# The second norm's row scaling: two multiplies on VectorE, or one on GpSimd and one in ScalarE's shift

## The chip, the cores and the metric

The kernel is one program on one core of a Trainium2 chip. The metric is the time of an execution on the device in microseconds (us); the time given for a kernel is the median of its runs. Engines are named as the profile names them: PE is TensorE (PEld its weight load), DVE is VectorE, ACT is ScalarE, POOL is GpSimd, SP is SyncE, which issues most DMAs.

## What is computed

One layer of a hybrid decoder runs for 512 prompt rows and 64 sample rows together, in fp32. The part that matters here lies between the attention half of the layer and the ConvFFN half:

```python
x = x + gt1 * mix
hn2 = _rmsnorm(x, g_norm2) * (1.0 + sc2) + sh2
u = hn2 @ w_up                       # 2048 -> 12288
```

with `_rmsnorm(x, g) = x * rsqrt(mean(x*x) + EPS) * g`. For the prompt there is one vector `sc2` and one `sh2`; for the samples there are eight of each.

## The kernel before, in words

Activations lie transposed: a channel is a row (a partition), a token is a column. `X` holds 16 tiles of 128 channels by 576 tokens (512 prompt, 64 samples). In this layout the reciprocal root `rs2` is one value for each column, the same in all partitions, so it is a full 128x576 tile; the factor `s2 = g_norm2 * (1 + sc2)` and the shift `sh2` (in `mod`, from column 48) are one value for each partition, for the prompt's columns.

Every fp32 product is made of three PE products of rounded parts (hi times hi, hi times lo, lo times hi), so each operand is split: ACT writes the rounded part ("hi"), DVE subtracts it from the value ("lo"). The up-projection goes further: it uses a seven-product scheme over 2x2 blocks (two halves of the channels, two halves of the tokens), which needs sums of blocks of the normed activations. So each pair of tiles `k` and `k + 8` passes through a buffer `ht[k % 3]` of 128 x 2 x 576, one of three, in these steps (KB = 8 pairs, k = 0 to 7):

- `scaled(k)` on DVE (line 2158, two instructions): `X * s2 * rs2` for the 512 prompt columns of both tiles. It counts `hp2_ready`. From k = 3 on it waits for `x3_ready` of pair k - 3, that is until its buffer is free.
- `shifted(k)` on ACT: adds the shift in place (line 1565, twice), copies the sample columns in (line 1569, twice), and writes two hi parts (lines 1572 and 1573).
- `parts_lo(k)` on DVE (lines 2164, 2165): the two lo parts.
- `parts_sums(k)` on DVE (lines 2171 to 2174): the block sums, in place; it counts `t_ready`.
- `sums_hi(k)` on ACT (line 1577): the hi parts of the four sums.
- `sums_lo(k)` on DVE (line 2178): their lo parts; it counts `x3_ready`, for which PE waits pair by pair (line 1141, products of line 1123) and which frees the buffer.

Each engine runs its instructions in the written order. DVE's order is: scaled(0), the samples' products (lines 2188, 2189), weight lo (2086), scaled(1), weight lo, and then for each k: parts_lo(k), sums_lo(k - 1), parts_sums(k), scaled(k + 2). ACT's order is shifted(0), and for each k: shifted(k + 1), sums_hi(k). POOL has nothing to do in this stretch: its queue stands between the last save of `X` to memory (line 2481) and the six stores of the recurrent state (from line 2502), which wait for copies that DVE makes after the loop. After the loop the up-projection's 48 tiles of weights follow, with PE as the engine that is hardly ever idle.

Of the kernel before, what the change touches and what calls it, by code (L numbers as in the profile page):

```python
# [17 lines left out]
ALU = mybir.AluOpType  # L18
ACT = mybir.ActivationFunctionType
# [4 lines left out]
SEQ = 512  # L24
# [8 lines left out]
KB = 8  # L33
# [197 lines left out]
def again(name, count):  # L231

    return count + SECOND_LIFE[name][1]
# [38 lines left out]
def build(nc, x_prompt, x_sample, c_prompt, c_sample, cache_k, cache_v, page_table,  # L272
# [10 lines left out]
    def sb(name, shape, dt=F32):  # L283
        return ctx.enter_context(nc.sbuf_tensor(name, shape, dt))

    def tmp(name, shape, dt=F32):
        return temps.enter_context(nc.sbuf_tensor(name, shape, dt))
# [3 lines left out]
    def sem(name):  # L291
        name = SECOND_LIFE.get(name, (name,))[0]
        if name not in names:
            names[name] = ctx.enter_context(nc.semaphore(name))
        return names[name]
# [4 lines left out]
    with ctx:  # L300
# [10 lines left out]
        X = sb("X", [P, KT, T])  # L311
# [6 lines left out]
        mod = sb("mod", [P, NM, CB])  # L318
# [85 lines left out]
        rs2 = tmp("rs2", [P, T])  # L404
        s2 = tmp("s2", [P, KT, CB])
# [13 lines left out]
        ht = [tmp(f"ht{i}", [P, 2, T]) for i in range(2)] + [ht2]  # L419
# [800 lines left out]
        def _(act):  # L1220
# [335 lines left out]
                               ps[:, (7, 6, 3)[q], :], ACT.Copy).then_inc(sem("cv_taken"), 1)  # L1556
            act.wait_ge(sem("x2_saved"), 16 * KT)
            act.wait_ge(sem("mod_turned"), 20)
            mtk = mt2[:, 0, :].rearrange("p (k n) -> p k n", n=SAMP)

            def shifted(k):
                h = ht[k % 3]
                act.wait_ge(sem("hp2_ready"), 2 * k + 2)
                for half, t in ((1, k), (0, k + KB)):
                    act.activation(h[:, half, 0:SEQ], h[:, half, 0:SEQ], ACT.Identity, bias=mod[:, 48 + t, 8:9])
                if k == 0:
                    act.wait_ge(sem("hs2_ready"), 1)
                for half, t in ((1, k), (0, k + KB)):
                    ins = act.activation(h[:, half, SEQ:T], mtk[:, t, :], ACT.Copy)
                ins.then_inc(sem("h_ready"), 1)  # L1570
                act.wait_ge(sem("h_ready"), again("h_ready", k + 1))
                act.activation(op0[:, k, 0, :], h[:, 1, 0:HALF], ACT.Copy)
                act.activation(ops[:, 4:6, k, 0, :], h[:, 0, :].rearrange("p (a n) -> p a n", a=2), ACT.Copy).then_inc(sem("x3_hi"), 1)

            def sums_hi(k):
                act.wait_ge(sem("t_ready"), again("t_ready", k + 1))
                act.activation(ops[:, 0:4, k, 0, :], ht[k % 3][:].rearrange("p b (a n) -> p (b a) n", a=2), ACT.Copy) \
                   .then_inc(sem("x3_hi"), 1)
            shifted(0)
            for k in range(KB):  # L1580
                if k + 1 < KB:
                    shifted(k + 1)
                sums_hi(k)
# [111 lines left out]
        def _(dve):  # L1695
# [8 lines left out]
            def take_mod(n, m0, bank, t):  # L1704

                dve.wait_ge(sem("mod_turned"), t + 1)
                dve.tensor_tensor(mod[:, m0:m0 + n, :], ps[:, bank, 448:448 + CB * n].rearrange("p (n c) -> p n c", c=CB),
                                  vec[:, m0:m0 + n].unsqueeze(2).to_broadcast([P, n, CB]), ALU.add) \
                   .then_inc(sem("mod_taken"), 1)
# [36 lines left out]
            def modulated(s_, t_, halves, rstd, m_shift, names4, lows=()):  # L1746

                hp_ready, hi_sem, hi_s, ready = (sem(n) for n in names4)

                def scaled(k):  # L1750
                    if k >= 2:
                        dve.wait_ge(ready, k - 1)
                    dve.scalar_tensor_tensor(halves[k % 2], X[:, k, 0:SEQ], s_[:, k, 8:9], rstd[:, 0:SEQ],
                                             ALU.mult, ALU.mult).then_inc(hp_ready, 1)
                scaled(0)
                for k in range(KT):
                    if k + 1 < KT:
                        scaled(k + 1)
                    if k in (2, 4, 6) and lows:
                        lo(lows, k // 2)  # L1760
                    if k == 0:
                        dve.wait_ge(hi_s, 1)
                        dve.tensor_tensor(act_lo[:, :, SEQ:T], t_.rearrange("p (k n) -> p k n", n=SAMP),
                                          act_hi[:, :, SEQ:T].bitcast(F32), ALU.subtract)
                    dve.wait_ge(hi_sem, k + 1)
                    dve.scalar_tensor_tensor(act_lo[:, k, 0:SEQ], halves[k % 2], mod[:, m_shift + k, 8:9],  # L1766
                                             act_hi[:, k, 0:SEQ].bitcast(F32), ALU.add, ALU.subtract).then_inc(ready, 1)
# [315 lines left out]
            def up_lo(j, jj, i):  # L2083
                dve.wait_ge(hi_done, operand(j, i) + 1)
                slot = (7 * jj + i) % SLOTS
                dve.tensor_tensor(w_lo[slot][:], weight(j, jj, i)[:], w_hi[slot][:].bitcast(F32), ALU.subtract).then_inc(lo_done, 1)  # L2086
# [64 lines left out]
            dve.wait_ge(sem("s2_ready"), 1)  # L2151
            ch.open()

            def scaled(k):
                if k >= 3:
                    dve.wait_ge(sem("x3_ready"), k - 2)
                for half, t in ((1, k), (0, k + KB)):
                    dve.scalar_tensor_tensor(ht[k % 3][:, half, 0:SEQ], X[:, t, 0:SEQ], s2[:, t, 8:9], rs2[:, 0:SEQ],
                                             ALU.mult, ALU.mult).then_inc(sem("hp2_ready"), 1)

            def parts_lo(k):
                h = ht[k % 3]
                dve.wait_ge(sem("x3_hi"), 1 if k == 0 else 2 * k)
                dve.tensor_tensor(op0[:, k, 1, :], h[:, 1, 0:HALF], op0[:, k, 0, :].bitcast(F32), ALU.subtract)
                dve.tensor_tensor(ops[:, 4:6, k, 1, :], h[:, 0, :].rearrange("p (a n) -> p a n", a=2),
                                  ops[:, 4:6, k, 0, :].bitcast(F32), ALU.subtract)

            def parts_sums(k):
                h = ht[k % 3]
                b11, b12, b21, b22 = h[:, 1, 0:HALF], h[:, 1, HALF:T], h[:, 0, 0:HALF], h[:, 0, HALF:T]  # L2170
                ch.step(dve.tensor_tensor(b11, b11, b12, ALU.subtract))
                ch.link(dve.tensor_tensor(b12, b22, b12, ALU.subtract))
                ch.link(dve.tensor_tensor(b22, b22, b11, ALU.add))
                dve.tensor_tensor(b21, b21, b22, ALU.subtract).then_inc(sem("t_ready"), 1)

            def sums_lo(k):
                dve.wait_ge(sem("x3_hi"), 2 * KB if k == KB - 1 else 2 * k + 3)
                dve.tensor_tensor(ops[:, 0:4, k, 1, :], ht[k % 3][:].rearrange("p b (a n) -> p (b a) n", a=2),  # L2178
                                  ops[:, 0:4, k, 0, :].bitcast(F32), ALU.subtract).then_inc(sem("x3_ready"), 1)
# [3 lines left out]
                                      s2[:, :, 0:NB].unsqueeze(3).to_broadcast(k4), ALU.mult))  # L2183
            up_sum(0, 0, 2)
            dve.wait_ge(sem("rs2_ready"), 2)
            scaled(0)
            s3 = mt2[:, 0, :].rearrange("p (k n) -> p k n", n=SAMP)
            ch.link(dve.tensor_tensor(s3, s3, rs2[:, SEQ:T].unsqueeze(1).to_broadcast([P, KT, SAMP]), ALU.mult))
            dve.tensor_tensor(s4, s4, mod[:, 48:48 + KT, 0:NB].unsqueeze(3).to_broadcast(k4), ALU.add).then_inc(sem("hs2_ready"), 1)
            dve.wait_ge(sem("hs2_ready"), 1)  # L2190
            up_lo(0, 0, 2)
            take_mod(6, M_OUT + 18, 4, 19)
            scaled(1)
            up_lo(0, 0, 3)
            dve.wait_ge(sem("x2_saved"), 16 * KT)
            dve.wait_ge(sem("ffn_state_turned"), 1)
            for k in range(KB):
                parts_lo(k)
                if k:
                    sums_lo(k - 1)  # L2200
                parts_sums(k)
                if k + 2 < KB:
                    scaled(k + 2)
            sums_lo(KB - 1)
            ch.close()
            dve.wait_ge(sem("lnew_turned"), again("lnew_turned", 1))
# [142 lines left out]
            for e in BY_DVE:  # L2349
                q, t = ENDS[e]  # L2350
# [5 lines left out]
        def _(pool):  # L2356
# [123 lines left out]
            def save_x(t):  # L2480
                pool.dma_start(x_save[:, bass.ds(T * t, T)], X[:, bass.ds(t, 1), :].rearrange("p a n -> p (a n)")) \
                    .then_inc(sem("x2_saved"), 16)
# [10 lines left out]
            for t in (KT - 2, KT - 1):  # L2493
                pool.wait_ge(sem("x2_ready"), t + 1)
                save_x(t)

            stored = sem("states_stored")
            pool.wait_ge(sem("lnew_taken"), 2)
            cl = lru_conv_prompt.rearrange("a b w (r c) -> (a b w r) c", c=P)
# [74 lines left out]
```

## Time and profile before

| | us |
|---|---|
| runs | 2991.23, 2991.69, 2986.03 |
| median | 2991.23 |
| span of the profiled execution | 2987.0 |
| PE busy in it | 2868.4 (96%) |
| DVE busy | 1763.6 (59%) |
| ACT busy | 1217.1 (41%) |
| POOL busy | 294.0 (10%) |

The span is from the first to the last instruction of one execution taken by the profiler; the page gives no other time for that execution, so what lies around its span is not separately known. The median of the runs is 4.2 us above the span, and the runs differ by 5.7 us among themselves. A busy share is an average over stages; the stage of the change is some 50 us of the 2987, from 1248.4 to 1297.9 us after the start.

### The profile page before, as it was taken

Reading aid. Unit: us, or ns where it says so; the run is one execution under the profiler, and the core shown is the slowest. Engines: PE = TensorE matmul, PEld = TensorE weight load, DVE = VectorE, ACT = ScalarE, POOL = GpSimd, SP = SyncE. Lnnn points to the kernel's source line nnn. Section 1 sums busy time; section 2 is a strip of 40 time slices with the busy share of each in tenths; the row PEclk is TensorE's granted clock in tenths of the full one; section 3 lists DMA queues with packets and bytes.
Section 4 is the critical chain, followed back from the end, with each engine's and each line's share of the span. In section 5 each row is a group of like instructions: output and inputs, shape, how many; then the busy total and the mean of one; then the engine's idle time right before and its main releaser. Section 6 shows DMA issues by size and latency. Waiting matters only on the chain.

```text
span 2987.0 us, 60886 instructions
## 1 busy us (share of the span) xinstructions
PE 2868.4 (96%) x24110; PEld 2717.9 (91%) x24110; DVE 1763.6 (59%) x2738; ACT 1217.1 (41%) x1481; POOL 294.0 (10%) x545
## 2 busy tenths in 40 slices
PE   6799999989999999779999999999999999999999
PEld 2499999868888899779999999999999999999999
DVE  0433343354544423598888888888888755555553
ACT  1444555554445311354444444444444422222222
POOL 0000000021222100011111111111111100000000
PEclk7899999999999999989999999999999999999999
DMA  9966555456777687323333333333333633333323
GB/s 335 342 168 172 162 165 162 130 176 195 234 214 224 201 236 217 99 84 115 111 99 112 110 105 109 106 113 109 99 114 111 201 107 106 105 108 103 108 80 107
DMA packets 608837, 444.53 MB, mean 149 GB/s; under 512 B 14553, under 2 KB 556111, under 8 KB 607453
## 3 DMA queue, kind: packets, MB, share of 16 engines
q1 hardware_dynamic: 584630, 353.39, 40.4%
q0 software_dynamic: 23904, 84.15, 8.8%
q10 hardware_dynamic: 144, 4.72, 0.4%
q8 instruction: 118, 1.93, 0.3%
q14 instruction: 41, 0.34, 0.0%
HBM read 408.14 MB, written 34.06 MB: 148 GB/s over the span
## 4 chain that ended last, share of the span: by engine, by line
PE 88%; DVE 5%; ACT 3%; DMA 2%; issue 1%; SPq 0%; POOL 0%; ACTq 0%; DVEq 0%; POOLq 0%
PE ps L722 42%; PE ps L1123 35%; PE ps L738 2%; DMA wide<-in_w_ada_dram 2%; PE ps L920 1%; PE ps L935 1%; PE ps L800 1%; PE ps L746 1%; PE ps L818 1%; PE ps L924 1%; PE ps L772 1%; PE ps L852 1%; PE ps L968 1%; ACT w_hi L1228 1%; DVE w_lo L1702 0%
## 5 line engine op out<-in xcount | busy, mean ns | idle before, releaser
L1123 PE MATMUL ps<-ops,w_hi 128*128 128x288 f32 x4608 | 919.7, 296 | 1.5 <-DVE w_lo L2086 1.5
L1123 PEld LDWEIGHTS ps<-ops,w_hi 128*128 128x128 f32 x4608 | 740.7, 189 | 1.8 <-DVE w_lo L2086 1.8
L1123 PE MATMUL ps<-ops,w_lo 128*128 128x288 f32 x2304 | 678.8, 295 | 0.0
L1702 DVE TENSOR_TENSOR w_lo<-raw,w_hi 128x1024 fp32r<-128x1024 f32 x240 | 293.9, 1225 | 640.7 <-ACT w_hi L1228 639.7
L722 PE MATMUL ps<-gs,w_hi 128*128 128x288 f32 x3072 | 533.8, 296 | 0.0
L1228 ACT ACTIVATE w_hi<-raw 128x1024 fp32r<-128x1024 f32 x240 | 253.7, 1057 | 669.6 <-PE ps L722 649.9
L722 PEld LDWEIGHTS ps<-gs,w_hi 128*128 128x128 f32 x3072 | 452.3, 189 | 0.0
L1123 PEld LDWEIGHTS ps<-ops,w_lo 128*128 128x128 f32 x2304 | 436.9, 190 | 0.0
L722 PE MATMUL ps<-act_hi,w_hi 128*128 128x288 f32 x1792 | 402.1, 306 | 20.9 <-DVE act_lo L1766 16.1
L722 PE MATMUL ps<-act_hi,w_lo 128*128 128x288 f32 x1792 | 384.4, 296 | 0.0
L722 PE MATMUL ps<-act_lo,w_hi 128*128 128x288 f32 x1792 | 384.2, 296 | 0.0
L722 PEld LDWEIGHTS ps<-act_hi,w_hi 128*128 128x128 f32 x1792 | 286.1, 190 | 47.9 <-issue 31.3
L722 PE MATMUL ps<-gs,w_lo 128*128 128x288 f32 x1536 | 328.9, 296 | 0.0
L722 PEld LDWEIGHTS ps<-act_lo,w_hi 128*128 128x128 f32 x1792 | 289.6, 189 | 0.0
L722 PEld LDWEIGHTS ps<-act_hi,w_lo 128*128 128x128 f32 x1792 | 289.3, 189 | 0.0
L1530 ACT ACTIVATE w_hi<-ax 128x1024 fp32r<-128x1024 f32 x144 | 152.8, 1061 | 260.2 <-PE ps L1123 254.6
L722 PEld LDWEIGHTS ps<-gs,w_lo 128*128 128x128 f32 x1536 | 247.5, 189 | 0.0
L2086 DVE TENSOR_TENSOR w_lo<-raw,w_hi 128x1024 fp32r<-128x1024 f32 x168 | 205.4, 1223 | 53.4 <-ACT w_hi L1530 53.4
L1530 ACT ACTIVATE w_hi<-raw 128x1024 fp32r<-128x1024 f32 x168 | 177.4, 1057 | 109.2 <-PE ps L1123 105.0
L2086 DVE TENSOR_TENSOR w_lo<-ax,w_hi 128x1024 fp32r<-128x1024 f32 x144 | 175.6, 1219 | 31.9 <-ACT w_hi L1530 31.9
L1123 PE MATMUL ps<-op,w_hi 128*128 128x288 f32 x768 | 157.2, 299 | 30.1 <-DVE ops L2178 30.1
L2222 DVE SCALAR_TENSOR_TENSOR uc<-up,vec,uc 128x592 f32<-128x592 f32 x192 | 159.8, 833 | 12.7 <-DVE uc L2222 6.3
(353 smaller groups left out, 3201.6 us busy)
## 6 DMA issues: line engine op xcount, KB each, us to landing
raw<-in_w_up_dram SPq DMA_DIRECT2D x120, 512.0 KB, 4.4
raw<-in_w_down_dram SPq DMA_DIRECT2D x128, 384.0 KB, 3.4
raw<-in_w_in_dram SPq DMA_DIRECT2D x80, 512.0 KB, 4.1
ada_q<-in_w_ada_dram SPq DMA_DIRECT2D x80, 512.0 KB, 5.5
wide<-in_w_ada_dram SPq DMA_DIRECT2D x32, 1024.0 KB, 10.7
page<-in_cache_k_dram POOLq DMA_DIRECT2D x64, 512.0 KB, 4.7
page<-in_cache_v_dram POOLq DMA_DIRECT2D x64, 512.0 KB, 4.6
ada_o<-in_w_ada_dram SPq DMA_DIRECT2D x48, 512.0 KB, 6.5
```

The source lines that it names most:

```text
L722: mm = pe.matmul(out[:, h, :], w[s][:, kk, :], x[:, row, h * HALF:(h + 1) * HALF], start=first and kk == kks[0] and w is w_hi and x is hi, ...
L738: mm = pe.matmul(ps[32 * j:32 * j + CW, bank, R0:R0 + P], cs[:, h * KB + kk, :], ring[:, slot, kk, :], start=False, stop=h == 1 and kk >= ...
L746: mm = pe.matmul(ps[:, bank, 448 + CB * j:448 + CB * (j + 1)], rows[:, j, :], sel[:], start=True, stop=True)
L772: mm = pe.matmul(ps[:, 1 + h, 0:HALF], neg_ones, sq[:, k % 2, h * HALF:(h + 1) * HALF], start=first, stop=last)
L800: mm = pe.matmul(ps[32 * j:32 * j + CW, bank, :], cs[:, WK * q + j, :], wide[:, (b + 4) % WIDE, j, :], start=q == 0, stop=q == 3, skip_gro ...
L818: pe.matmul(ps[:, b, c:c + QW[j]], kf[:, j * P:(j + 1) * P], qf[:, j * P:SEQ], start=True, stop=True)
L1123: mm = pe.matmul(ps[:, bank, 0:HALF], w[slot][:, kk, :], moving(i, kk, low), start=i not in ADDED and kk == 0 and w is w_hi and not low, s ...
L1228: act.activation(w_hi[s][:], raw[s][:], ACT.Copy).then_inc(hi_done, 1)
L1530: act.activation(w_hi[n % SLOTS if isinstance(n, int) else (7 * jj + i) % SLOTS][:], weight(j, jj, i)[:], ACT.Copy) \
L1702: dve.tensor_tensor(w_lo[s][:], raw[s][:], w_hi[s][:].bitcast(F32), ALU.subtract).then_inc(lo_done, 1)
L2086: dve.tensor_tensor(w_lo[slot][:], weight(j, jj, i)[:], w_hi[slot][:].bitcast(F32), ALU.subtract).then_inc(lo_done, 1)
L2222: dve.scalar_tensor_tensor(uc[which][:], up[which][:, w:w + SEQ + NB * 10], col, uc[which][:], ALU.mult, ALU.add).then_inc(done, 1)
```

## The change

The multiplication by `s2` and `rs2` is split. POOL takes `scaled`: it multiplies `X` by `rs2` (a tensor_tensor of two SBUF tiles instead of DVE's scalar_tensor_tensor), twice for each pair, into the same buffers and with the same count of `hp2_ready` and the same wait for `x3_ready`. ACT's shift, which was `h + shift`, becomes `h * s2 + shift`: the row's factor is given as the instruction's scale operand, beside its bias operand. DVE's `scaled` is gone from all its places. New waits: ACT waits once for `s2_ready`; POOL waits for `rs2_ready` and `sq2_used`, at k = 1 for `mod_turned`, at k = 2 for `ffn_state_turned` (the memory of the second and third buffer was used otherwise until then). POOL's new work stands after its last save of `X` and before the stores of the recurrent state.

```diff
             act.wait_ge(sem("x2_saved"), 16 * KT)
             act.wait_ge(sem("mod_turned"), 20)
+            act.wait_ge(sem("s2_ready"), 1)
...
                 for half, t in ((1, k), (0, k + KB)):
-                    act.activation(h[:, half, 0:SEQ], h[:, half, 0:SEQ], ACT.Identity, bias=mod[:, 48 + t, 8:9])
+                    act.activation(h[:, half, 0:SEQ], h[:, half, 0:SEQ], ACT.Identity, bias=mod[:, 48 + t, 8:9], scale=s2[:, t, 8:9])
...
-            def scaled(k):
-                if k >= 3:
-                    dve.wait_ge(sem("x3_ready"), k - 2)
-                for half, t in ((1, k), (0, k + KB)):
-                    dve.scalar_tensor_tensor(ht[k % 3][:, half, 0:SEQ], X[:, t, 0:SEQ], s2[:, t, 8:9], rs2[:, 0:SEQ],
-                                             ALU.mult, ALU.mult).then_inc(sem("hp2_ready"), 1)
...
             dve.wait_ge(sem("rs2_ready"), 2)
-            scaled(0)
...
-            scaled(1)
...
                 parts_sums(k)
-                if k + 2 < KB:
-                    scaled(k + 2)
...
+            def scaled(k):
+                if k == 1:
+                    pool.wait_ge(sem("mod_turned"), 20)
+                if k == 2:
+                    pool.wait_ge(sem("ffn_state_turned"), 1)
+                if k >= 3:
+                    pool.wait_ge(sem("x3_ready"), k - 2)
+                for half, t in ((1, k), (0, k + KB)):
+                    pool.tensor_tensor(ht[k % 3][:, half, 0:SEQ], X[:, t, 0:SEQ], rs2[:, 0:SEQ], ALU.mult).then_inc(sem("hp2_ready"), 1)
+            pool.wait_ge(sem("rs2_ready"), 2)
+            pool.wait_ge(sem("sq2_used"), 1)
+            for k in range(KB):
+                scaled(k)
```

## Rows read from the trace of the kernel before

**Rows 1.** Waits, 1248.4 to 1298: engine, line waited for: us, times, longest.
```profile
PE ps L1123 <- DVE ops L2178: 30.1, 8, 14.1
ACT ops L1577 <- DVE ht L2174: 12.5, 8, 3.1
```
**Rows 2.** Timeline of DVE, one turn: start, length, engine, line, operation.
```profile
1264.13 1.41 DVE L2158 SCALAR_TENSOR_TENSOR ht<-X,s,rs 128x512 f32<-128x512 f32 x2
1265.46 0.45 DVE L2164 TENSOR_TENSOR op<-ht,op 128x288 fp32r<-128x288 f32 x1
...
1269.49 1.41 DVE L2158 SCALAR_TENSOR_TENSOR ht<-X,s,rs 128x512 f32<-128x512 f32 x2
```
**Rows 3.** Timeline of ACT, the same turn.
```profile
1269.60 1.16 ACT L1577 ACTIVATE ops<-ht 128x1152 fp32r<-128x1152 f32 x1 [1.35 <-DVE ht L2174]
1270.93 1.33 ACT L1565 ACTIVATE ht<-ht,mod 128x512 f32<-128x512 f32 x2 [0.16 <-DVE ht L2158]
...
1272.93 0.67 ACT L1573 ACTIVATE ops<-ht 128x576 fp32r<-128x576 f32 x1
```
**Rows 4.** Timeline of DVE at the loop's end, where no scaling is left.
```profile
1292.21 1.36 DVE L2178 TENSOR_TENSOR ops<-ht,ops 128x1152 fp32r<-128x1152 f32 x1 [0.19 <-ACT ops L1577]
...
1296.52 1.36 DVE L2178 TENSOR_TENSOR ops<-ht,ops 128x1152 fp32r<-128x1152 f32 x1 [1.23 <-ACT ops L1577]
```
**Rows 5.** Timeline of ACT and DVE at the loop's start.
```profile
1248.45 1.41 DVE L2158 SCALAR_TENSOR_TENSOR ht<-X,s,rs 128x512 f32<-128x512 f32 x2 [2.29 <-ACT rs L1550]
1251.64 1.34 ACT L1565 ACTIVATE ht<-ht,mod 128x512 f32<-128x512 f32 x2
1253.65 0.67 ACT L1573 ACTIVATE ops<-ht 128x576 fp32r<-128x576 f32 x1
1256.02 0.45 DVE L2164 TENSOR_TENSOR op<-ht,op 128x288 fp32r<-128x288 f32 x1
```
**Rows 6.** Instructions of one line: count, ns least/median/most, first and last start, form.
```profile
L1565 ACT ACTIVATE ht<-ht,mod x16: 705/722/730, 1251.6 to 1287.6; 128x512 f32<-128x512 f32 x16
L1593 ACT ACTIVATE uc<-up,vec x96: 866/870/883, 1312.0 to 2357.4; 128x592 f32<-128x592 f32 x96
L2520 POOL COPY cv<-up x96: 208/530/1232, 1317.9 to 2362.7; 128x16 f32 x80, 128x16 f32<-128x16 f32 x16
```
**Rows 7.** POOL's groups before 600: count, busy us, mean ns, idle before.
```profile
L2402 POOL MEMSET X<- 128x1024 f32 x1 | 1.0, 957 | 0.1
L2365 POOL MEMSET cs<- 128x512 f32 x1 | 0.5, 519 | 0.0
```
**Rows 8.** Timeline in the up-projection, POOL beside DVE.
```profile
1515.75 0.21 POOL L2520 COPY cv<-up 128x16 f32 x1
1515.91 1.23 DVE L2086 TENSOR_TENSOR w_lo<-raw,w_hi 128x1024 fp32r<-128x1024 f32 x1 [0.45 <-ACT w_hi L1530]
...
1518.78 1.22 DVE L2103 TENSOR_TENSOR ax<-raw,ax 128x1024 f32<-128x1024 f32 x1
1519.03 1.02 POOL L2519 COPY cv<-up 128x2 f32 x1 [3.06 <-DVE uc L2222]
...
1519.92 1.22 DVE L2086 TENSOR_TENSOR w_lo<-raw,w_hi 128x1024 fp32r<-128x1024 f32 x1
1519.98 1.22 POOL L2520 COPY cv<-up 128x16 f32 x1
```
**Rows 9.** Timeline of PE and POOL ahead of the loop.
```profile
1243.93 0.54 POOL L2481 DMA_DIRECT2D x_save<-X  x1 [13.39 <-DVE X L2147]
1245.48 1.40 PE L746 MATMUL ps<-sel,mod_rows_o 128*128 128x10 f32 x12
1246.74 1.51 PE L1112 MATMUL ps<-ident,str_ 128*128 128x128 f32 x12
```
**Rows 10.** Stretches: us, busy (x) of PE, PEld, DVE, ACT, POOL; PEclk, DMA share, GB/s.
```profile
1262.00:1267.00 5.00, 3.22 (x12) 2.90 (x12) 4.93 (x10) 3.49 (x7) 0.00 (x0) 0.55 0.01 3
1267.00:1272.00 5.00, 1.89 (x12) 1.64 (x12) 4.93 (x10) 3.46 (x7) 0.00 (x0) 1.00 0.00 0
```

## The prediction

> **What bounds the kernel now.** I read the waits first, then the timelines of the engines, because over the whole span the busy shares only say that PE is nearly always busy. In the stretch of the change it is not: the waits show PE standing 30.1 us, in 8 waits, for the lo part of the sums that DVE writes last for each pair [rows 1]. So the end of this stage is set by whatever feeds PE here. DVE's timeline says which engine that is: one turn goes from one `scaled` to the next, 1264.13 to 1269.49, 5.36 us, with no idle time noted in between [rows 2]. ACT has room in the same turn: it stands 1.35 us for the sums and 0.16 us for `scaled` [rows 3]. POOL is idle. DVE is the bound of eight turns, and each us that DVE's path gains or loses in this loop shifts everything after it by as much: PE, the next weight loads and the stores all start from the loop's end.
>
> **What is removed.** The two instructions of `scaled` take 1265.46 - 1264.13 = 1.33 us of DVE's turn [rows 2], 0.67 us each, so 16 of them are 10.6 us. The turn without them is 5.36 - 1.33 = 4.03 us by instruction time. It can't quite be reached: `sums_lo(k)` needs ACT's sums, which start only when the block sums of k are made. At the end of the loop, where no scaling is left, one sees the turn as it then is: from one `sums_lo` at 1292.21 to the next at 1296.52, 4.31 us; the idle time noted is 0.19 us in the turn that still has the next `parts_lo` to run, 1.23 us in the last, which has none [rows 4]. Six turns (k = 0 to 5) have a `scaled` and would gain 5.36 - 4.31 = 1.05 each, 6.3 us. The two pairs ahead of the loop (2.66 us of DVE) gain less, because `parts_lo(0)` also waits for ACT's first hi parts: they end at 1253.65 + 0.67 = 1254.3 and DVE starts at 1256.02 [rows 5], so at most 1.6 us. Together 7.9 us if POOL's work costs nobody anything: that is the ceiling of the gain.
>
> **What is added on ACT.** The shift gets a second operand read per partition. The rows have such an instruction, line 1593, with scale and bias, 870 ns for 592 columns, beside 722 ns for 512 with a bias alone [rows 6]. ACT's price of a column follows from the hi parts, 1.16 us for 1152 and 0.67 us for 576 [rows 3], 0.85 ns; so 80 columns are 68 ns and the scale operand about 80 ns. Two per pair are 0.16 us of a turn in which ACT stands 1.51 us now. In a turn of 4.31 us ACT's 3.84 us (5.36 less 1.51) would become 4.0 and still fit. Cost nought; with that cover gone it would be 16 x 0.08 = 1.3 us.
>
> **The new waits.** `mod_turned` and `ffn_state_turned` are counted by PE's work that ends at 1246.9 and 1248.25, and POOL's last save is issued by 1244.5, all ahead of 1248.45, when DVE starts on the reciprocal root today [rows 5, 9]. `s2` is older than all of these; DVE waits for it before any of this today. So these cost nothing. Behind POOL's new work only the six stores of the recurrent state are queued, which wait for copies that DVE makes after the loop anyway. ACT waits behind POOL's pair as it waited behind DVE's. The chain round a buffer (x3_ready, POOL's pair, shift, sums, x3_ready) spans three turns, and a pair of 2.4 us or even 3 fits in it.
>
> **What is added on POOL, and what it does to DVE.** The trace has no POOL instruction that multiplies two tiles. The nearest rows are its memsets: 519 ns for 512 columns, 957 ns for 1024 [rows 7], so one stream costs 438 ns for 512 columns, 0.86 ns a column, and some 80 ns besides. A tensor_tensor moves three such streams. If the two reads share one path and the write runs beside them, it holds that path 2 x 438 = 0.88 us; if all three come one after the other, 1.31 us. I take 1.1, between them.
>
> That would be free if POOL worked beside DVE, but the rows speak against it. POOL's copy of 16 columns takes 0.21 us when DVE is idle (1515.75, DVE starts at 1515.91), and between 208 and 1232 ns over the 96 [rows 6, 8]. The long ones have DVE in a tensor_tensor of two SBUF tiles: the copy at 1519.03 ends at 1520.05, DVE's instruction at 1520.00; the copy at 1519.98 ends at 1521.20, DVE's next at 1521.14 [rows 8]. So a reading POOL instruction doesn't get through while DVE reads two tiles, and gets through at the border between two DVE instructions. Every DVE instruction of the loop reads two SBUF tiles. No row shows the reverse, DVE waiting for POOL, since POOL's copies of 2 to 16 columns are too short to be seen; the value from both sides is nothing, and the whole of POOL's hold. I take the whole: a path that POOL can't enter while DVE is on it is most simply one path with one user. The Trainium skill, SBUF — State Buffer, section Who interferes with whom, says just that: a VectorE instruction with two SBUF inputs and a GpSimd instruction that reads SBUF exclude each other, and whichever starts second is blocked for the whole of the first. The trace agrees for POOL blocked by DVE; the other direction no row here shows.
>
> With that, DVE's path pays for each of POOL's 16 instructions what it saved on its own, and more: 16 x (1.1 - 0.67) = +6.9 us. Seen by turns: 4.03 + 2 x 1.1 = 6.2 us instead of 5.36 in the five turns that hold a pair, and six of POOL's instructions among the four long DVE instructions ahead of `parts_lo(0)` and in the first turn. DVE's idle 0.28 us a turn is swallowed by POOL's share. With the ends, 16 x (0.88 - 0.67) = +3.4 and 16 x (1.31 - 0.67) = +10.2 us. The Trainium skill, GPSIMD Engine Reference, section 3.1, gives 4497 ns for a GpSimd add of 2048 columns; an estimate from that page, a quarter for 512, is 1.12 us, and the sum by it would be +7.2.
>
> One thing more at the end: PE's clock moves between its two levels in this stage. Two stretches with one group of 12 products each show what that costs: 3.22 us busy at a mean clock of 0.55, 1.89 us at 1.00 [rows 10], 1.3 us between 1.2 and 2.4 GHz. Only the last group, for k = 7, lies on the path. I put it at nothing, and 1.3 us into the upper end.
>
> **The rivals.**
> 1. *POOL waits for DVE, but DVE doesn't wait for POOL.* Then POOL's two instructions, each with up to one DVE instruction of waiting before it, take under 4 us of a 4.31 us turn, and the gain is the ceiling worked out above, 7.9 us, less what late pairs cost ACT: to 4 us if they take longer. 2991.2 - 7.9 = 2983.3, to 2987. For it: no row shows DVE lengthened by POOL. Against it: the sharp ends in [rows 8], which look like one lock. It decides from the point where DVE's own instruction keeps its length while POOL runs.
> 2. *The path is shared by the cycle.* POOL's hold of 0.88 us is then filled into cycles that DVE leaves, the gaps of about 0.07 us at each start and the 0.28 us wait a turn, and DVE's instructions lengthen by the rest. Of 1.75 us of POOL's reading in a turn some 0.75 is hidden: 4.31 - 0.28 + 1.0 = 5.0 us a turn against 5.36, about 2 us gained: 2989. Against it: a copy of two columns would then not wait a whole DVE instruction [rows 8].
> 3. *The shift becomes the bound* (the change doesn't free what it says): ACT at 4.0 us a turn is under DVE's 4.03 and under any turn with contention, so this adds at most the 1.3 us above, within the other cases.
>
> **How the numbers follow.** The sum is made on the profiled execution (span 2987.0); the median lies 4.2 us above it, and the runs spread by 5.7 us. I add the difference to the median: 2991.2 + 6.9 = 2998.1. DVE blocked in turn: 0.64; rival 1: 0.24; rival 2, with rival 3 in it: 0.12. The likeliest case's own range is 2991.2 + 3.4 to 2991.2 + 10.2 + 1.3, 2994.6 to 3002.7. Rival 1 holds more than 0.2, so the range reaches to it: 2983.5 to 3002.7. A difference of 0.2%, 6.0 us, is about what a measurement can tell from none. Of the first case about two thirds lie above +6.0 us (a hold over 1.04 us), 0.44 slower and 0.20 same; rival 1 gives 0.20 faster and 0.04 same; rival 2 0.02 faster and 0.10 same. So faster 0.22, same 0.34, slower 0.44.
>
> **What the profile after would show.** Right: POOL rows of line `scaled` of 1.2 us or more that end where DVE's begin; DVE's rows of 288 columns (0.45 us now) drawn out, or idle gaps of about 1 us before them, twice in a turn; the turn at about 6.2 us in the five turns with a pair; ACT's shift at about 0.80 us; PE's wait for line 2178 longer than 30.1 us. Wrong: DVE's rows unchanged and a turn near 4.3 us (rival 1), or all of DVE's rows a little longer and a turn near 5 (rival 2). A POOL multiply under 0.7 us would make even the first case a gain.

## The result, and the profile after

| | before | changed |
|---|---|---|
| median of 8 runs | 2992.19 us | 2999.14 us |
| lowest to highest | 2986.03 to 2995.52 | 2993.83 to 3001.56 |
| span of the profiled execution | 2987.0 | 2997.6 |

The ratio is 1.0026, with a 95% interval of 1.0017 to 1.0035: 7.8 us slower, 5.1 to 10.5. The forecast was 6.9 us, 2998.1. Of the profiled execution the changed kernel gives both numbers: it took 2999.08 us, 1.5 more than its span.

Lines have moved in the changed kernel: the shift is line 1566, the lo parts 2158 and 2159, the block sums 2165 to 2168, ScalarE's sums 1578, the lo part of the sums 2172, GpSimd's product 2495. The waits of the changed kernel between 1240 and 1310 us (engine, line waited for: us, times, longest):

```profile
PE ps L1123 <- DVE ops L2172: 35.0, 8, 16.5
ACT ops L1578 <- DVE ht L2168: 17.9, 8, 3.1
ACT ht L1566 <- POOL ht L2495: 2.9, 2, 1.7
DVE ops L2172 <- ACT ops L1578: 2.6, 8, 1.2
```

PE waits 35.0 us for DVE, where it waited 30.1 [rows 1], ACT waits longer for the block sums, and hardly for POOL. So DVE still sets the pace and is later. How, its timeline shows, one turn (start, length, engine, line, operation):

```profile
1264.39 1.36 DVE L2172 TENSOR_TENSOR ops<-ht,ops 128x1152 fp32r<-128x1152 f32 x1 [0.19 <-ACT ops L1578]
1265.67 0.45 DVE L2165 TENSOR_TENSOR ht<-ht 128x288 f32<-128x288 f32 x1
1266.04 1.56 DVE L2166 TENSOR_TENSOR ht<-ht 128x288 f32<-128x288 f32 x1
1267.63 1.44 DVE L2167 TENSOR_TENSOR ht<-ht 128x288 f32<-128x288 f32 x1
1269.11 0.46 DVE L2168 TENSOR_TENSOR ht<-ht 128x288 f32<-128x288 f32 x1
1269.48 0.45 DVE L2158 TENSOR_TENSOR op<-ht,op 128x288 fp32r<-128x288 f32 x1
1269.85 0.75 DVE L2159 TENSOR_TENSOR ops<-ht,ops 128x576 fp32r<-128x576 f32 x1
1270.79 1.36 DVE L2172 TENSOR_TENSOR ops<-ht,ops 128x1152 fp32r<-128x1152 f32 x1 [0.19 <-ACT ops L1578]
```

and POOL's and ACT's timelines beside it:

```profile
1249.28 12.22 POOL L2495 TENSOR_TENSOR ht<-X,rs 128x512 f32<-128x512 f32 x6 [4.03 <-ACT rs L1550]
1265.83 2.92 POOL L2495 TENSOR_TENSOR ht<-X,rs 128x512 f32<-128x512 f32 x2 [4.33 <-DVE ops L2172]
...
1270.67 1.50 ACT L1566 ACTIVATE ht<-ht,mod,s 128x512 f32<-128x512 f32 x2
```

A turn is now 1270.79 - 1264.39 = 6.40 us, where it was 5.36 [rows 2]. When `sums_lo` ends, a buffer is free, and POOL starts its pair (1265.83). As the lengths tell, its first product gets through behind the first block sum, its second behind the next. The two block sums that DVE starts meanwhile, lines 2166 and 2167, stand in the trace with 1.56 and 1.44 us instead of 0.45: an instruction of 0.45 us with 1.0 to 1.1 us of waiting inside it. The wait isn't shown as idle time of DVE, so its busy total even rises, from 1763.6 to 1770.6 us. The instructions ahead of the loop show the same on larger pieces: the sample shift and the two weight lo parts, of 1024 columns, took 2.20, 2.20 and 2.18 us instead of 1.22. The first and the last of them, the first lo part, and ACT's hi part that this one needs:

```profile
1250.49 2.20 DVE L2182 TENSOR_TENSOR mt<-mt,mod 128x1024 f32<-128x1024 f32 x1
...
1254.98 2.18 DVE L2087 TENSOR_TENSOR w_lo<-raw,w_hi 128x1024 fp32r<-128x1024 f32 x1
1257.22 1.40 DVE L2158 TENSOR_TENSOR op<-ht,op 128x288 fp32r<-128x288 f32 x1
```
```profile
1256.42 0.67 ACT L1574 ACTIVATE ops<-ht 128x576 fp32r<-128x576 f32 x1
```

For the experiments I count the stage from the end of the reciprocal root on ACT to the end of the last `sums_lo` on DVE. Before it is 1248.41 to 1297.88, 49.47 us; changed 1249.19 to 1306.33, 57.14 us, 7.67 us more. This is sharper than the whole time: what follows the stage took 1689.0 to 1689.5 us in eight of nine profiles (1691.3 in the changed kernel's, for which PE's clock accounts, see below), while the root ended anywhere from 1246.9 to 1253.9 us, so most of the spread of the times arises before the stage.

### The profile page after: what moved, and what is told of

The parts are those of the page before. It is cut to its first block, busy times and chain, and to the rows that moved or that the text cites. A ratio compares the mean times of both kernels' runs of the same rounds, so it can differ in the third digit from the quotient of the medians.

```text
span 2997.6 us, 60890 instructions
## 1 busy us (share of the span) xinstructions
PE 2875.2 (96%) x24110; PEld 2724.1 (91%) x24110; DVE 1770.6 (59%) x2722; ACT 1218.4 (41%) x1481; POOL 318.5 (11%) x561
## 4 chain that ended last, share of the span: by engine, by line
PE 88%; DVE 5%; ACT 3%; DMA 3%; issue 1%; SPq 0%; POOL 0%; ACTq 0%; DVEq 0%; POOLq 0%
PE ps L722 41%; PE ps L1123 35%; PE ps L738 2%; DMA wide<-in_w_ada_dram 2%; PE ps L920 1%; PE ps L935 1%; PE ps L800 1%; DMA ada_o<-in_w_ada_dram 1%; PE ps L746 1%; PE ps L818 1%; PE ps L924 1%; PE ps L772 1%; PE ps L852 1%; PE ps L968 1%; ACT w_hi L1228 1%
```

## The experiments

The theory: DVE and POOL exclude each other, one whole instruction at a time, while both read SBUF and DVE reads two tiles there; each of POOL's products costs DVE its hold. The price of 1.14 us in some of the expectations is what the stage's 7.67 us and the full 10.6 us of DVE's scaling give over 16 products. The first rival (A) is the handing over: late pairs, ACT's longer shift, the new waits.

**POOL fills instead of multiplying.**

```diff
-                    pool.tensor_tensor(ht[k % 3][:, half, 0:SEQ], X[:, t, 0:SEQ], rs2[:, 0:SEQ], ALU.mult).then_inc(sem("hp2_ready"), 1)
+                    pool.memset(ht[k % 3][:, half, 0:SEQ], 0.5).then_inc(sem("hp2_ready"), 1)
```

> The changed kernel, but GpSimd fills the buffers with a constant (it writes 512 columns and reads nothing) in place of multiplying, 16 times in the same places with the same counts and waits; so the scaling by the root is left out. The stage is counted from the end of the reciprocal root on ScalarE to the end of VectorE's last lo part of the sums: 49.5 us before, 57.1 us changed. Theory (one path: VectorE and GpSimd exclude each other while both read, for whole instructions): without a read VectorE is not held up, its block sums keep 0.45 us, the turn is 4.3 us, the stage 41 to 43 us, the time 7 to 8 us under before (ratio about 0.9975). Rival A (the loss comes from handing the work over: GpSimd's late pairs, ScalarE's longer shift, the new waits): all of that is still there, so the stage stays at or above 50 us. Rival B (any GpSimd instruction holds VectorE up, writes too): block sums drawn out by up to 0.5 us twice a turn, stage 48 to 49 us.

The stage took 41.85 us (1248.31 to 1290.16), the ratio to before is 0.9965 (0.9952 to 0.9978). The timelines of DVE and POOL in this kernel, one turn:

```profile
1262.92 1.36 DVE L2172 TENSOR_TENSOR ops<-ht,ops 128x1152 fp32r<-128x1152 f32 x1 [0.20 <-ACT ops L1578]
1264.20 0.45 DVE L2165 TENSOR_TENSOR ht<-ht 128x288 f32<-128x288 f32 x1
1264.57 0.45 DVE L2166 TENSOR_TENSOR ht<-ht 128x288 f32<-128x288 f32 x1
1265.05 0.46 DVE L2167 TENSOR_TENSOR ht<-ht 128x288 f32<-128x288 f32 x1
...
1267.23 1.36 DVE L2172 TENSOR_TENSOR ops<-ht,ops 128x1152 fp32r<-128x1152 f32 x1 [0.19 <-ACT ops L1578]
```
```profile
1264.34 0.99 POOL L2495 MEMSET ht<- 128x512 f32 x2 [3.32 <-DVE ops L2172]
```

POOL writes the same buffers at the same place in the turn (1264.34, right after `sums_lo`), and the block sums beside it keep 0.45 us; the turn is 4.31 us. The handing over and ACT's longer shift are in this kernel and cost nothing that shows. A fill is shorter than a product, so the pairs are less late here; but in the changed kernel's turns ACT doesn't wait for POOL at all, its 2.9 us are two waits for the first two pairs. So in the turns rival A is out.

At the loop's start lateness does count. Two of the rows above, in the filling kernel:

```profile
1249.61 1.22 DVE L2182 TENSOR_TENSOR mt<-mt,mod 128x1024 f32<-128x1024 f32 x1
...
1254.53 0.46 DVE L2158 TENSOR_TENSOR op<-ht,op 128x288 fp32r<-128x288 f32 x1 [1.18 <-ACT ops L1574]
```

From the root's end to the first lo part it takes 6.22 us here and 8.03 in the changed kernel, 1.81 more. There POOL's first six products, held up by DVE, take 12.22 us, and ACT's hi parts of the first pair end only at 1256.42 + 0.67 = 1257.09. DVE's holds alone and the late pair alone would have brought the first lo part to nearly the same time, so these 1.81 us belong to the clash, but not to DVE's hold alone.

The kernel also prices the reading: 57.14 - 41.85 = 15.3 us for 16 products, 0.96 us each in the stage. The hold itself is longer. DVE's drawn-out rows, each less the same row here, come to 6.0 us for the first six products and 10.4 us for the ten of the five turns: 16.4 us, 1.03 each. Some 1.2 us of this falls into the time in which DVE stands for ACT here (1.18 us at 1254.53).

**ACT's part alone.** ACT's scale operand stays, the product goes back to DVE's old places:

```diff
+            def scaled(k):
+                if k >= 3:
+                    dve.wait_ge(sem("x3_ready"), k - 2)
+                for half, t in ((1, k), (0, k + KB)):
+                    dve.tensor_tensor(ht[k % 3][:, half, 0:SEQ], X[:, t, 0:SEQ], rs2[:, 0:SEQ], ALU.mult).then_inc(sem("hp2_ready"), 1)
```

> ScalarE's part of the change alone: its shift takes the row's factor as scale operand, and VectorE multiplies X by the root in the old places, as a plain product of two tiles; GpSimd does nothing new. Theory: ScalarE's longer shift (0.80 instead of 0.72 us) is hidden, VectorE's product is shorter than the old instruction by 0.06 us (a product of 512 columns in the up-projection has 0.685 us against 0.744), 16 times: the stage 48 to 49 us against 49.5, the time the same as before within 0.1%. Rival A (the longer shift costs): 16 x 0.08 us = 1.3 us or more on the path, stage 50.5 to 51 us.

The stage took 48.50 us (1253.91 to 1302.41), 0.97 less than before; the ratio is 0.9996 (0.9987 to 1.0005), no difference that the times can tell. The groups of this kernel in the stage (count, shape | busy us, mean ns | idle before):

```profile
L1566 ACT ACTIVATE ht<-ht,mod,s 128x512 f32<-128x512 f32 x16 | 12.2, 807 | 0.5 <-DVE ht L2159 0.3
L2159 DVE TENSOR_TENSOR ht<-X,rs 128x512 f32<-128x512 f32 x16 | 10.3, 684 | 2.3 <-ACT rs L1550 2.3
```

ACT's shift is longer by 0.09 us and hidden; DVE's product is 0.06 us shorter than the old scalar_tensor_tensor of 0.744. This is the half of the change that is worth keeping, and by the stage 1 us is what it is worth.

**One tile of each pair on POOL.**

```diff
...
+                for half, t in ((0, k + KB),):
+                    dve.tensor_tensor(ht[k % 3][:, half, 0:SEQ], X[:, t, 0:SEQ], rs2[:, 0:SEQ], ALU.mult).then_inc(sem("hq2_ready"), 1)
...
-                for half, t in ((1, k), (0, k + KB)):
+                for half, t in ((1, k),):
                     pool.tensor_tensor(ht[k % 3][:, half, 0:SEQ], X[:, t, 0:SEQ], rs2[:, 0:SEQ], ALU.mult).then_inc(sem("hp2_ready"), 1)
```

> The change, but of each pair only one tile is multiplied by GpSimd and the other by VectorE in its old places. Theory (one path, each of GpSimd's products costs VectorE its whole hold of 1.14 us and saves VectorE's own): 8 x 1.14 + 8 x 0.61 - 16 x 0.67 = +3.3 us, stage 52 to 53.5 us; the loss is in proportion to the number of products on GpSimd. Rival A (a cost of handing over, once for each pair): the loss stays near 7 us, stage 56 to 57 us. Rival C (GpSimd's one product per turn fits into gaps): stage at or under 48 us.

The stage took 52.22 us (1246.95 to 1299.17), 2.75 more than before; the ratio is 1.0006 (0.9997 to 1.0016). DVE's timeline in this kernel, part of a turn:

```profile
1266.26 1.35 DVE L2179 TENSOR_TENSOR ops<-ht,ops 128x1152 fp32r<-128x1152 f32 x1
1267.53 0.45 DVE L2172 TENSOR_TENSOR ht<-ht 128x288 f32<-128x288 f32 x1
1267.90 1.55 DVE L2173 TENSOR_TENSOR ht<-ht 128x288 f32<-128x288 f32 x1
1269.48 0.46 DVE L2174 TENSOR_TENSOR ht<-ht 128x288 f32<-128x288 f32 x1
```

One product a turn draws out one block sum, by 1.10 us. The loss grows with the number of products, but not in proportion: 2.75 us for 8, 7.67 for 16. One reason is in the first row: with a product left on DVE, `sums_lo` (line 2179 here) starts without the 0.19 us of standing for ACT.

**Each product twice.** POOL makes each product, waits for its end, and makes it again.

```diff
+                    pool.tensor_tensor(ht[k % 3][:, half, 0:SEQ], X[:, t, 0:SEQ], rs2[:, 0:SEQ], ALU.mult).then_inc(sem("hq2_ready"), 1)
+                    pool.wait_ge(sem("hq2_ready"), again("hq2_ready", 2 * k + 2 - half))
                     pool.tensor_tensor(ht[k % 3][:, half, 0:SEQ], X[:, t, 0:SEQ], rs2[:, 0:SEQ], ALU.mult).then_inc(sem("hp2_ready"), 1)
```

> The changed kernel, but GpSimd makes each product twice (32 instead of 16, the second after the first's end). Theory: every further product holds VectorE for 1.14 us: 16 x 1.14 = 18 us more than the changed kernel, stage about 75 us, the span about 3016 us; a turn with a pair about 8.6 us. Rival A (cost of handing over only): the turn grows only where ScalarE waits for the pair; a pair of four products, 4.8 us, is above the 3.6 us that the chain round a buffer leaves, so 5 to 8 us more, stage 62 to 65 us.

The stage took 72.81 us (1250.47 to 1323.28), the span 3012.4: 15.7 us more than the changed kernel's stage for 16 more products, 0.98 us each. That is 2 us under the theory's figure. This kernel and the three after it have one execution each; I read their stages and rows, not their times. DVE's timeline, ahead of the loop and in a turn, and POOL's:

```profile
1262.96 0.79 DVE L2158 TENSOR_TENSOR op<-ht,op 128x288 fp32r<-128x288 f32 x1 [4.54 <-ACT ops L1574]
...
1278.58 1.54 DVE L2158 TENSOR_TENSOR op<-ht,op 128x288 fp32r<-128x288 f32 x1
...
1280.71 1.34 DVE L2172 TENSOR_TENSOR ops<-ht,ops 128x1152 fp32r<-128x1152 f32 x1
...
1288.87 1.35 DVE L2172 TENSOR_TENSOR ops<-ht,ops 128x1152 fp32r<-128x1152 f32 x1
```
```profile
1255.04 2.31 POOL L2495 TENSOR_TENSOR ht<-X,rs 128x512 f32<-128x512 f32 x1
...
1259.54 1.27 POOL L2495 TENSOR_TENSOR ht<-X,rs 128x512 f32<-128x512 f32 x1
```

The 2 us are missing in the turns. A turn is 1288.87 - 1280.71 = 8.16 us, not 8.6: the fourth hold falls on a lo part (1.54 us at 1278.58), and DVE no longer stands for ACT before `sums_lo`. The turn is the 4.03 us of DVE's own instructions and four holds of 1.03. Ahead of the loop the six further products cost 6.8 us up to the first `sums_lo`, 1.14 each, but there most of it is DVE's 4.54 us of standing for ACT, which waits for the late first pair. In that time POOL works alone, and a product takes 1.27 us; against DVE's instructions of 1024 columns it takes 2.31.

**The block sums' second operand from PSUM.**

```diff
-                ch.step(dve.tensor_tensor(b11, b11, b12, ALU.subtract))
-                ch.link(dve.tensor_tensor(b12, b22, b12, ALU.subtract))
+                other = ps[:, 7, 0:HALF]
+                ch.step(dve.tensor_tensor(b11, b11, other, ALU.subtract))
+                ch.link(dve.tensor_tensor(b12, b22, other, ALU.subtract))
...
```

> The changed kernel, but VectorE's four block sums of a pair take their second operand from PSUM (288 columns of a bank that nobody writes then), not from the buffer in SBUF; so the sums are not those of the scheme. Same count, same size, same order. Theory (it is the two SBUF inputs that exclude GpSimd's reading): the four sums keep 0.45 us while GpSimd multiplies beside them; GpSimd's pair of 2.1 us starts with them and only what is left after their 1.7 us meets the next lo parts: a turn of 4.6 to 5.0 us instead of 6.4, stage 47 to 50 us against 57.1 changed and 49.5 before. Rival (any VectorE work beside a reading GpSimd is held up): sums still drawn out to 1.5 us, turn 6.4, stage 57.

The stage took 48.50 us (1249.11 to 1297.61). DVE's and POOL's timelines in this kernel:

```profile
1268.13 1.34 DVE L2173 TENSOR_TENSOR ops<-ht,ops 128x1152 fp32r<-128x1152 f32 x1
1269.40 0.44 DVE L2166 TENSOR_TENSOR ht<-ht,ps 128x288 f32<-128x288 f32 x1
1269.76 0.44 DVE L2167 TENSOR_TENSOR ht<-ht,ps 128x288 f32<-128x288 f32 x1
1270.23 0.46 DVE L2168 TENSOR_TENSOR ht<-ht,ps 128x288 f32<-128x288 f32 x1
1270.72 0.46 DVE L2169 TENSOR_TENSOR ht<-ht,ps 128x288 f32<-128x288 f32 x1
1271.10 1.32 DVE L2158 TENSOR_TENSOR op<-ht,op 128x288 fp32r<-128x288 f32 x1
...
1273.01 1.34 DVE L2173 TENSOR_TENSOR ops<-ht,ops 128x1152 fp32r<-128x1152 f32 x1
```
```profile
1269.55 2.56 POOL L2496 TENSOR_TENSOR ht<-X,rs 128x512 f32<-128x512 f32 x2 [2.33 <-DVE ops L2173]
```

POOL multiplies from 1269.55 on, and the four sums run beside it at their own 0.44 to 0.46 us. The first instruction after them that reads two SBUF tiles again, the lo part at 1271.10, is held up by what is left of POOL's pair (1.32 us instead of 0.45). The turn is 4.88 us. So it is not POOL's presence but the pair of SBUF inputs on DVE that makes the clash.

**POOL copies.** It reads one tile instead of two.

```diff
+                    pool.tensor_copy(ht[k % 3][:, half, 0:SEQ], X[:, t, 0:SEQ]).then_inc(sem("hp2_ready"), 1)
```

> The changed kernel, but GpSimd copies X into the buffer (it reads one tile, not two) in place of multiplying; so the scaling by the root is left out. Theory (VectorE is held up as long as GpSimd's reading lasts): one stream of 512 columns, about 0.45 us by the fills' 0.44 us, in place of 1.04: a turn of about 5.2 us, stage 46.5 to 50 us. Rival (the hold is that of the whole GpSimd instruction, whatever it reads): above 0.52 us each and the more the longer the copy lasts, stage 50 to 57 us.

The stage took 46.33 us (1247.88 to 1294.21), just under the range that I gave; the turn 5.01 us. DVE's timeline:

```profile
1265.43 0.45 DVE L2165 TENSOR_TENSOR ht<-ht 128x288 f32<-128x288 f32 x1
1265.80 0.86 DVE L2166 TENSOR_TENSOR ht<-ht 128x288 f32<-128x288 f32 x1
1266.70 0.75 DVE L2167 TENSOR_TENSOR ht<-ht 128x288 f32<-128x288 f32 x1
```

The two sums are longer by 0.41 and 0.29 us, 0.35 in the mean: (5.01 - 4.31) / 2. A copy holds DVE a third as long as a product, not half; why not half, no run shows.

**Each product in two halves of 256 columns.**

```diff
+                    for c in (0, 256):
+                        pool.tensor_tensor(ht[k % 3][:, half, c:c + 256], X[:, t, c:c + 256], rs2[:, c:c + 256], ALU.mult).then_inc(sem("hp2_ready"), 1)
```

> The changed kernel, but each product of 512 columns is made as two of 256 on GpSimd (32 instructions, the same columns). Theory (the hold is in proportion to the columns read): each holds VectorE for about 0.5 us, up to four of VectorE's instructions a turn are drawn out by that, and the stage stays at 57 to 60 us. Rival (the hold is a price per GpSimd instruction): 16 further instructions of 1.04 us, stage up to 72 us.

The stage took 55.74 us (1249.78 to 1305.52), under the theory's 57 to 60 and 1.4 under the changed kernel. DVE's timeline, one turn:

```profile
1271.75 1.34 DVE L2172 TENSOR_TENSOR ops<-ht,ops 128x1152 fp32r<-128x1152 f32 x1
1273.02 0.44 DVE L2165 TENSOR_TENSOR ht<-ht 128x288 f32<-128x288 f32 x1
1273.39 0.99 DVE L2166 TENSOR_TENSOR ht<-ht 128x288 f32<-128x288 f32 x1
1274.42 0.88 DVE L2167 TENSOR_TENSOR ht<-ht 128x288 f32<-128x288 f32 x1
1275.34 0.88 DVE L2168 TENSOR_TENSOR ht<-ht 128x288 f32<-128x288 f32 x1
1276.14 0.98 DVE L2158 TENSOR_TENSOR op<-ht,op 128x288 fp32r<-128x288 f32 x1
...
1277.72 1.35 DVE L2172 TENSOR_TENSOR ops<-ht,ops 128x1152 fp32r<-128x1152 f32 x1
```

Four instructions are drawn out by 0.42 to 0.55 us each, 1.9 us together against 2.09 for two whole products: the hold goes with the columns, and no price per POOL instruction shows. The turn is 5.97 us, less than 6.40, and the 0.19 us for which DVE stood before `sums_lo` is gone. The last of the four holds falls on the lo part (line 2158), that is, into the time in which ACT makes the sums that `sums_lo` waits for; there the hold is paid out of a wait that was there anyway, as in the doubled kernel.

## Why the prediction was right, and where its sum was not

- **The bound.** Right: DVE sets the stage's pace, and what it gains or loses goes through to the end. The stages are 41.85, 49.47, 57.14 and 72.81 us in the filling, old, changed and doubled kernel, and the remainder behind them is the same 1689 us within half a us, but for 2 us more in the changed kernel's own profile, which are PE's clock (last point).
- **What is removed.** The ceiling was right: put at 7.9 us, where the filling kernel has 49.47 - 41.85 = 7.62, and its turn is the 4.31 us that the loop's end had shown [rows 4].
- **ACT's scale operand** was put at 80 ns and nought on the path. Measured: 800 ns in the changed kernel against 716, and ACT's part alone made the stage shorter, not longer.
- **The new waits** at nothing: right. POOL starts at 1249.28, 0.09 us after the root. ACT does wait 2.9 us for the first two pairs, which the prediction had not priced; DVE was held up by POOL so long there that it came to its first lo part only at 1257.22, 0.13 us after ACT's hi parts were done, so the two paths are nearly level.
- **The direction that no row showed.** The prediction took DVE as blocked for the whole of POOL's hold, and this is what the sums of 1.56 and 1.44 us show. The signs named beforehand are there: POOL's products of 1.4 to 2.3 us, two sums a turn drawn out, ACT's shift at 0.80 us, PE's wait at 35.0 us. The Trainium skill's rule (SBUF — State Buffer, Who interferes with whom), that the two contend when GpSimd reads SBUF and VectorE has two inputs there, is borne out here in both directions. POOL's fills hold nobody up (sums of 0.45 us), an operand in PSUM lifts the hold (0.44 to 0.46 us), and POOL's product takes 2.31 us against DVE's long instructions and 1.27 alone. That the second is blocked for the whole of the first is more than the rows show: DVE lost 1.03 us to a product that takes 1.27. Rival 1 (DVE not held up) is out by the rows of the changed kernel, rival 2 (sharing by the cycle) by the form of the delay: single instructions drawn out by a whole hold, their neighbours untouched, and a turn of 6.40 instead of 5.0 us.
- **The sum.** It came out near, 6.9 against 7.67 us for the stage, by two errors that nearly cancel, and that is luck. The hold was 1.03 us, not 1.1: 1.2 us too much over the 16 products. But the saving was entered with the full 10.6 us of DVE's instructions, on the ground that POOL's share would swallow DVE's waits for ACT; this step failed in the turns. It held ahead of the loop, where the holds do swallow some 1.2 us of waiting. In the turns the holds fall on the block sums, and the wait before `sums_lo` comes after them: 0.19 us of idle time stand in every turn of the changed kernel, as at the old loop's end [rows 4], where the old turns with a `scaled` have none. So the saving is 7.62 + 1.2 = 8.8 us, 1.8 less than entered, and six times the 0.28 us of the prediction are 1.7 of it. From the measured terms, 16.4 - 8.8 = +7.6 us, measured 7.67; in the turns, 4.31 + 2 x 1.04 = 6.39, measured 6.40. The split and the doubled kernel show the condition under which the step would have held: a hold that falls on the lo parts.
- **PE's clock at the end** was entered with nothing, up to 1.3 us, for the last group alone. In this profile it cost about 2 us, and most of them behind the last group. Stretches of 6 us from the stage's end, in the changed and in the split kernel (length, PE busy (x), PEclk, DMA share, GB/s):

```profile
1306.33:1312.33 6.00, 5.40 (x21) 0.50 0.83 233
```
```profile
1305.52:1311.52 6.00, 4.45 (x31) 1.00 0.84 236
```

  The changed kernel's PE runs there at a granted clock of 0.50, the lower level of 1.2 GHz, and makes 21 products where the split kernel's makes 31 at 1.00. Before that, in the last 10 us of the stage, it was busy for 6.5 us, all at 0.50. The remainders of the nine profiles follow this clock: 1689.0 to 1689.1 us in the four that have 1.00 from the stage's end, 1689.5 in the four that have 0.50 for the first 2 us, 1691.3 here. The split and the doubled kernel have the same holds and 1.00, so the holds by themselves don't bring it about. Why the clock rose later here, and in how many of the eight runs, isn't shown.

## What to carry to other kernels

Before moving elementwise work from VectorE to an idle GpSimd, look at how many of its operands and of VectorE's lie in SBUF: if GpSimd reads while VectorE has two-tile instructions to run, the two took turns here, and the move pays only if GpSimd's reading is shorter than the instruction saved (here 1.03 against 0.67 us, the latter not even saved in full). In these runs filling, and VectorE work with an operand in PSUM, ran beside it freely. And an instruction that was held up looks busy in these traces: compare its length with that of the same form elsewhere, since no idle time tells of it.

## What the runs showed of the hardware that I had not expected

- A GpSimd copy of 512 columns holds VectorE 0.35 us, a product of two tiles 1.03: three times as long for twice the reading.
- GpSimd's writing alone holds up nobody: 0.50 us a fill, block sums beside it unchanged at 0.45 us.
- A VectorE instruction of the same size with one operand in PSUM took 0.44 to 0.46 us right beside a running GpSimd product, where the one from SBUF took 1.44 to 1.56.
- Of the times' spread, most arises before this stage: the root's end lies 7.0 us apart between the earliest and the latest of nine profiles, while the 1689 us behind the stage agree within 0.5 us in eight of them, and the 0.4 us between two groups of these, like the 2 us of the ninth, go with PE's granted clock behind the stage.
